# Final mixer tile and attention: a new order of scores, states, norm and sums

## The diff under test

In PE's program for the last mixer tile, the first `att_scores(0, 0)` comes after `scores(3, 2)` and `scores(3, 3)` instead of before `chain(3, 0)`, `updates(3, 1)` comes before `att_scores(0, 1)`, and the eight `sums("X1", ...)` are spread in pairs instead of standing in one run. DVE does `mask_scores(3, 0)`, `mask_scores(3, 1)` and `states(3, 0)` before six of the eight parts of the norm of attention tile 0, and the first `att_max` after the second masks. ACT does `att_exp(0, 0)` after the first copy of the second states, and the remaining copies before `att_norm(0, 0)`. In attention, `att_scores(a + 1, 0)` comes before `att_T(a, 3)` instead of after it. No arithmetic is added or removed.

```diff
--- before.py
+++ after.py
@@ -663,17 +663,23 @@
             scores(3, 0, "L01")
             scores(3, 1, "L01")
             updates(3, 0)
-            att_scores(0, 0, "L34")
             chain(3, 0, "L01")
             kd_T(7, 1, "L2")
             scores(3, 2, "ST")
             scores(3, 3, "ST")
+            sums("X1", 0)
+            sums("X1", 1)
+            att_scores(0, 0, "L34")
+            sums("X1", 2)
+            sums("X1", 3)
+            updates(3, 1)
             att_scores(0, 1, "L34")
-            updates(3, 1)
+            sums("X1", 4)
+            sums("X1", 5)
             att_T(0, 0, "L2")
-            for kc in range(8):
-                sums("X1", kc)
             chain(3, 1, "L01")
+            sums("X1", 6)
+            sums("X1", 7)
             o_sums(3, 0)
             att_T(0, 1, "L2")
             o_sums(3, 1)
@@ -712,10 +718,13 @@
                     if todo:
                         sums(nxt, todo.pop(0))
 
+                if a < 3:
+                    att_scores(a + 1, 0, "S")
+                    one()
                 att_T(a, 3, "X")
                 one()
                 if a < 3:
-                    for piece in ("S0", "X0", "X1", "S1", "X2", "T0", "X3", "S2", "X4", "T1", "X5", "S3", "X6", "T2", "X7"):
+                    for piece in ("X0", "X1", "S1", "X2", "T0", "X3", "S2", "X4", "T1", "X5", "S3", "X6", "T2", "X7"):
                         k = int(piece[1])
                         if piece[0] == "S":
                             att_scores(a + 1, k, "S")
@@ -1058,14 +1067,14 @@
             kdT_copy(7, 0)
             for n in range(4):
                 states_bf(3, 0, n)
-            att_exp(0, 0)
             o_square(3, 0)
             kdT_copy(7, 1)
             states_bf(3, 1, 0)
+            att_exp(0, 0)
+            for n in range(1, 4):
+                states_bf(3, 1, n)
             att_norm(0, 0)
             att_exp(0, 1)
-            for n in range(1, 4):
-                states_bf(3, 1, n)
             att_T(0, 0)
             o_square(3, 1)
             att_norm(0, 1)
@@ -1415,17 +1424,18 @@
                 r(6)
                 if i == 3:
                     r(7)
-                    next_norm(2, 3)
+                    mask_scores(3, 0)
+                    mask_scores(3, 1)
                 mult_qe(i, 2)
                 mult_qe(i, 3)
+                if i == 3:
+                    states(3, 0)
                 mult_ke(i, 1)
                 mult_kx(i, 1)
                 if i < 3:
                     r(7)
                 else:
-                    mask_scores(3, 0)
-                    mask_scores(3, 1)
-                    next_norm(4, 5, 6, 7)
+                    next_norm(2, 3, 4, 5, 6, 7)
                 if i == 0:
                     copy_VO()
 
@@ -1448,16 +1458,15 @@
                     v.wait_ge(s_pn, 4 * (k - 2) + 4)
                 v.reciprocal(stat[:, k % 2, 8:12], stat[:, k % 2, 4:8]).then_inc(s_rd, 1)
 
-            states(3, 0)
-            att_max(0, 0)
             o_gate(3, 0)
             mask_scores(3, 2)
             mask_scores(3, 3)
+            att_max(0, 0)
+            states(3, 1)
             att_rden(0, 0)
             att_max(0, 1)
-            states(3, 1)
+            o_gate(3, 1)
             att_rden(0, 1)
-            o_gate(3, 1)
             wait_full(("v", 7, 3))
             norm("X1", xt[:, XSLOT[XT[1]]], hq[1])
             mix(3)
```

## The computation

```python
h = rmsnorm(x, norm_mix_g)
q_pre, f_pre, i_pre, g_pre, p = split(h @ w_in)
f = lb + (1 - lb) * sigmoid(f_pre); k = 1 - f; q = silu(q_pre)
o = hgrn2_chunkwise(q, k, i_pre, log(f))          # scores, states, o = intra + inter
o_a = rmsnorm_per_head(o) * hgrn_norm_g * silu(g_pre)
o_b = multiscale_pool(p, w_pool, pool_scale)
x = x + concat(o_a, o_b) @ w_out                  # the mixer

hq = rmsnorm(x, norm_x_g)                         # cross-attention, 256 memory tokens, 4 heads
probs = softmax(xq @ xk * HEAD_DIM ** -0.5)
x = x + (probs @ xv) @ w_xo

hf = rmsnorm(x, norm_ffn_g)                       # MLP
x = x + square(relu(hf @ w_ff1)) @ w_ff2
return rmsnorm(x, final_norm_g)
```

## Baseline

| | us |
|---|---|
| median of 3 runs | 1096.11 (1095.03 to 1098.82) |
| profiled execution, its own time | 1097.29 |
| its span, slowest core (all cores 1089.1 to 1095.8) | 1095.8 |
| PE busy | 968.1 (88%) |
| DVE busy | 441.0 (40%) |
| ACT busy | 387.6 (35%) |
| POOL busy | 420.9 (38%) |

### One profiled run, no edit

The page is one execution under the profiler, slowest core; times in us unless marked ns, Lnnn a source line. Parts: engine busy times, 40 slices in busy tenths (PEclk is TensorE's granted clock), DMA queues, the critical chain, the costliest instruction groups (busy, mean ns, idle before and its releaser), DMA issues.

```text
span 1095.8 us, 17497 instructions; the slowest of 8 cores (1089.1 to 1095.8 us)
## 1 busy us (share of the span) xinstructions
PE 968.1 (88%) x4872; PEld 458.8 (42%) x4872; DVE 441.0 (40%) x716; ACT 387.6 (35%) x743; POOL 420.9 (38%) x433
## 2 busy tenths in 40 slices
PE   1768989649978898679999999999999999999996
PEld 0224554324444444334444444444444444444443
DVE  2288423813844837653453413322222222222345
ACT  2266533534445444454565311211111111111343
POOL 3666036227456375222112565433222333322210
PEclk9889999889999999789999999999999999999998
DMA  8999540281040022202400771003600400000114
GB/s 151 286 200 199 95 78 1 87 186 45 39 117 1 1 78 77 39 1 78 77 1 1 122 125 24 1 1 55 100 1 1 77 1 1 1 1 2 77 78 154
DMA packets 16598, 72.94 MB, mean 67 GB/s; under 512 B 2560, under 2 KB 4736, under 8 KB 12032
## 3 DMA queue, kind: packets, MB, share of 16 engines
q0 software_dynamic: 4896, 32.70, 18.3%
q1 hardware_dynamic: 11616, 39.13, 10.9%
HBM read 89.85 MB, written 14.68 MB: 95 GB/s over the span
## 4 chain that ended last, share of the span: by engine, by line
PE 69%; DVE 10%; issue 6%; DMA 6%; ACT 4%; POOL 2%; DVEq 0%; SPq 0%; ACTq 0%; POOLq 0%
PE psum L349 28%; PE psum L703 19%; PE psum L639 4%; PE psum L657 3%; PE psum L344 3%; DVE sb_scr L1148 3%; PE psum L564 3%; PE psum L486 2%; DMA sb_xt<-x 2%; DMA sb_xt<-xp 2%; PE psum L758 2%; PE psum L363 2%; DMA vo_spill<-sb_xt 1%; DVE sb_scr L1307 1%; PE psum L438 1%
## 5 line engine op out<-in xcount | busy, mean ns | idle before, releaser
L349 PE MATMUL psum<-sb_scr,sb_wreg 128*128 128x512 bf16 x1312 | 304.9, 386 | 18.4 <-DVE sb_scr L1148 10.5
L1296 DVE TENSOR_TENSOR sb_xt<-sb_xt,psum 128x512 f32<-128x512 f32 x184 | 124.0, 684 | 328.8 <-PE psum L703 284.3
L1751 POOL TENSOR_TENSOR sb_scr<-sb_scr 128x512 bf16<-128x512 f32 x128 | 132.3, 1040 | 243.3 <-ACT sb_scr L1102 243.3
L1579 POOL TENSOR_TENSOR sb_scr<-sb_xt 128x512 bf16<-128x512 f32 (+1 forms) x132 | 142.2, 1095 | 212.9 <-PE psum L344 155.1
L349 PEld LDWEIGHTS psum<-sb_scr,sb_wreg 128*128 128x128 bf16 x1312 | 128.3, 99 | 177.9 <-issue 32.3
L1102 ACT ACTIVATE sb_scr<-psum 128x512 f32<-128x512 f32 x128 | 76.4, 597 | 348.3 <-PE psum L349 328.6
L703 PE MATMUL psum<-sb_scr,sb_wreg 128*128 128x512 bf16 x736 | 162.6, 379 | 0.2
L1148 DVE SCALAR_TENSOR_TENSOR sb_scr<-sb_xt,sb_gains,psum 128x512 bf16<-128x512 f32 x128 | 86.9, 741 | 76.4 <-ACT psum L797 76.4
L703 PEld LDWEIGHTS psum<-sb_scr,sb_wreg 128*128 128x128 bf16 x736 | 72.0, 98 | 87.2 <-issue 1.6
L344 PE MATMUL psum<-sb_scr,sb_ones 128*128 128x512 bf16 (+1 forms) x160 | 58.3, 400 | 41.0 <-POOL sb_scr L1579 30.2
L639 PE MATMUL psum<-sb_wreg,sb_scr 128*128 128x512 bf16 x256 | 63.8, 407 | 6.5 <-DVE sb_scr L1148 6.3
(11 more groups left out here) (145 smaller groups left out, 1046.2 us busy)
## 6 DMA issues: line engine op xcount, KB each, us to landing
sb_wreg<-w_ff POOLq DMA_DIRECT2D x12, 1024.0 KB, 12.9
sb_xt<-xp SPq DMA_DIRECT2D x16, 512.0 KB, 16.3
sb_xt<-x SPq DMA_DIRECT2D x16, 512.0 KB, 13.9
y<-sb_xt SPq DMA_DIRECT2D x16, 512.0 KB, 3.0
sb_wreg<-w_in POOLq DMA_DIRECT2D x5, 1024.0 KB, 19.4
sb_scr<-w_ff POOLq DMA_DIRECT2D x4, 1024.0 KB, 16.3
sb_wreg<-w_xk POOLq DMA_DIRECT2D x2, 1024.0 KB, 17.7
sb_scr<-w_xv POOLq DMA_DIRECT2D x2, 1024.0 KB, 17.5
```

Source lines behind the costliest of these rows:

```text
L349: ins = pe.matmul(bank[b], w[:, kc, c0:c0 + 128], src[:, kc, :], start=(kc == 0), stop=(kc == 7))
L1296: v.tensor_tensor(x[:, dc, :], x[:, dc, :], bank[b], ALU.add).then_inc(s_res, 1)
L1579: p.tensor_tensor(sq_at(n, kc)[:, 0:w], src[:, kc, :], src[:, kc, :], ALU.mult).then_inc(s_sq, 1)
L1751: p.tensor_tensor(uT[c % 2][:, fc, :], r, r, ALU.mult).then_inc(s_u, 1)
```

## A guess before measuring

From 435 to 484 us a latency chain through all engines, not PE, was taken as the bound. Terms 3.7 + 3.6 - 4.5 = 2.8 us won, less 0.3 us at the boundaries, gave 1093.6 us, range 1088.5 to 1097.5 us.

## On the chip

Change in run time: +0.26%.

| | before | changed |
|---|---|---|
| median, us (20 runs each) | 1096.12 | 1098.93 |
| ratio to before, 95% interval | | 1.0026 [1.0017, 1.0035] |
| profiled execution, its own time, us | 1097.29 | 1099.13 |
| its span, slowest core (all cores), us | 1095.8 (1089.1 to 1095.8) | 1097.6 (1086.6 to 1097.6) |

What follows compares the result with a forecast made beforehand.

Steps and rivals of the forecast that it cites:

- a gain of 2.8 us: Last mixer tile, up to its output projection: 3.7 us and 3.6 us won, less 4.5 us lost.
- 3.7 us won by pulling the second scores into PE's wait for the norm: Last mixer tile: first chain, second transposes and second scores fill PE's 6.29 us gap, so 3.7 us come forward.
- 3.6 us won by spreading the sums: Last mixer tile: spreading the run of sums, paced by POOL's squares, gives back 3.6 us.
- 4.5 us lost by later first attention scores: Last mixer tile: norm behind states, more PE work ahead; first attention scores start some 4.5 us later, still at low clock.
- 0 to 0.5 us lost: Three attention boundaries together: 0 to 0.5 us lost, entered in the sum as 0.3 us; only the first wins about 1 us.
- about 1 us won by earlier scores: Attention boundaries: next scores start only about 1 us earlier, since they need the next norm, ending at 538.14 us.
- 1.1 us lost for a copy left bare: Attention boundaries: the transposes' copy, before hidden behind scores, stands bare before the first attention output, about 1.1 us each.
- slow case: Mixer delay reaches tile 1's norm, boundaries add 1.1 us each with low clock: about 1100.2 us; slower by over 0.3%: 0.09.

## Looking back

### Why the prediction was wrong

The prediction was 1093.6 us, 2.5 us faster, with a range up to 1097.5 us. Measured were 1098.93 us, slower by 0.26% [0.17%, 0.35%]. The main cause is the swap at the attention boundaries, where the next tile's first scores were put ahead of the last transposes: run alone on the old kernel it took 1101.23 us, slower by 0.45% [0.28%, 0.62%], and it lengthened attention from 153.5 to 157.2 us.

- **Mixer tile: total right, in part by luck.** Forecast was a gain of 2.8 us between the third and the fourth output projection. The stretch went from 51.8 to 49.3 us, and with the new mixer order alone the kernel took 1093.10 us, 0.22% faster [0.04%, 0.40%]. Two wrong sizes, of 1.2 and 1.5 us, cancelled.
- **Mixer tile: its terms were only partly right.** The forecast had 3.7 us won by pulling the second scores into PE's wait for the norm, 3.6 us won by spreading the sums, and 4.5 us lost by later first attention scores. The two terms on the scores net to 0.8 us lost. Measured, spreading the sums alone won 4.8 us (51.8 to 47.0; the kernel took 1092.33 us, 0.56% faster), and the new order of scores then lost 2.3 us (47.0 to 49.3). With the new order of scores and the sums still in one run the stretch took 55.3 us and the kernel 1101.69 us, 0.49% slower. The first attention scores moved 4.9 us later against the third output projection (21.5 us behind its last group in place of 16.5 us), as forecast. The mis-sized term is the 3.7 us: the 6.29 us wait for the norm was filled, but the second transposes then waited 3.56 us for POOL, the second attention scores 1.99 us, and the attention transposes 3.96 us for a softmax that had been moved back.
- **Boundaries: the step that failed.** The prediction put all three together at 0 to 0.5 us lost, from about 1 us won by earlier scores at each and 1.1 us lost for a copy left bare. Both sizes were nearly right: the scores start 0.8 us earlier against the end of the attention output, and PE waits 1.25 us for the copy. What was left out is that the transposes and a sum (0.66 us from 541.69 to 542.35 us) now stand behind the scores, in front of the attention output, where before they ran while the next tile's norm was still being made, ahead of the scores. From the start of the scores to the attention output it now takes 7.43 us in place of 5.35 us, 2.1 us more for a start 0.8 us earlier: 1.3 us lost, and the stretch between the outputs indeed went from 9.2 to 10.5 us. The first boundary, whose norm had long been done, gained 0.6 us; the two others lost 1.3 us each (the last of them went from 7.5 to 8.8 us on the six cores where it ran at the full clock).
- **Boundaries: the clock.** The remaining 1.7 us or so are one more stretch at the low clock on every core. The prediction named such a stretch in its slow case only, and gave it no price even there. In the changed kernel the scores took 5.30 us at one boundary and 3.61 us at the next, after the same wait of 2.73 us, and the first up projection after the last boundary took 3.29 us in place of 1.89 us. Between 536 and 542 us the mean granted clock was 0.72, where 1 is the level of 2.4 GHz and 0.5 that of 1.2 GHz, which is (1 - 0.72) x 6 = 1.7 us lost. The Trainium skill ("TensorE: Matmul & The Clock Gate", section on HAM oscillation) counts the loss as half of the throttled time; the trace agrees, with 5.30 - 3.61 = 1.7 us for the same 16 matmuls. Put together: 2 x 1.3 - 0.6 + 1.7 = 3.7 us, measured 3.5 us (153.5 to 157.0).
- **What confirmed it.** With the next tile's second scores moved ahead of the first attention output, so that they cover the copy, and the swap and the new mixer order kept, the kernel took 1092.85 us, 0.25% faster than before the change, and attention 153.8 us. The wait of 2.73 us for the norm was still there, the waits for the copy were gone, and so was the second low-clock stretch. That the second stretch comes with the swap while the copy is bare is shown by the runs (two such stretches on 15 of 16 cores and three on one, against none or one on every core where no boundary was swapped); why is open.

The Trainium skill ("Perfetto Trace Analysis", section on the optimization strategy) advises finding a gap on the engine that matters, what ends it, and then making that start sooner or finish faster. Of the two parts of this change that moved other work into a gap instead, both lost (2.3 us and 3.5 us); the part that let the releaser start sooner, the spread sums, gained 4.8 us: POOL, for whose squares PE had waited 3.6 us, itself stood 13.88 us for PE's sums before, and 4.01 us with the sums in pairs.

What stays open: the stretches of the two profiled executions give 3.5 - 2.5 = 1.0 us lost, the times 2.8 us. That the time is that of the slowest core explains at most 0.3 us of the difference: this core lay 4.2 us above the mean of the eight in 32 executions of the kernel before and 4.5 us in 19 of the changed one. The mean of the eight cores itself went from 1090.3 us (1091.1 us in another 14 executions) to 1093.0 us, while the profiled execution stood at 1091.6 us before and 1093.0 us after. So a part is that the one profiled execution of the kernel before was slower than most of its kind; where the others differ wasn't traced.

### What to carry to other kernels

A gap on the busiest engine is not yet a place to put work: write down what the moved work was covering where it stood, and what now stands between it and the next instruction that has to start. An instruction that was free inside a wait is paid for once it comes behind it, and here a copy on another engine needed independent work between its producer and its reader (a copy of 1.0 us left PE waiting 1.25 us, three times). Sums or other small work paced by a two-buffer producer are better spread in pairs than issued in one run on the critical engine, and when a change has several parts, each is timed alone: here one part of three held the whole gain.

### What the runs showed of the hardware

The low clock is not decided by the length of the wait just ahead of it. In the changed kernel, after the same wait of 2.73 us, TensorE ran at the low level at one boundary (16 matmuls in 5.30 us) and not at the next (3.61 us). In the kernel before, after the same wait of 1.54 us and the same transposes of 1.53 us, it did at the second boundary (5.30 us) and not at the third (3.61 us).

Nor do the waits inside attention alone decide how many such stretches there are. With the sums spread, PE waited 4.6 us in all in attention, three times, as in the kernel before, yet seven of eight cores had no low-clock stretch there, where seven of eight had one before. With the swap and its 10.7 us of waits there were two. So a loss of 1.7 us in attention can come or go with a change in the stage ahead; what decides it wasn't found.
